# A hybrid decoder step with 64 experts: list rows spread over partitions, expert order signalled earlier, shared outputs stored from another queue

**Profile.** How to read it: one execution, slowest core, us unless ns; L and a number is a source line. 1 busy time by engine, 2 the same in 40 slices (tenths; PEclk the granted TensorE clock), 3 DMA queues, 4 the chain that set the end, 5 groups by cost and what they waited for, 6 DMA issues and landing times.

```text
span 1102.8 us, 13691 instructions
## 1 busy us (share of the span) xinstructions
PE 933.6 (85%) x4773; PEld 440.7 (40%) x4773; DVE 403.8 (37%) x975; ACT 201.2 (18%) x414; POOL 243.5 (22%) x301
## 2 busy tenths in 40 slices
PE   4989987987988898689898887997888979998784
PEld 3564555455534554234333332332323324333231
DVE  5947457857773653123212111111111111111116
ACT  6050031041213121111111110111101111111103
POOL 1910029011300166101111111021111220222013
PEclk9989998998989898889999998998989999999898
DMA  9720220232126117989999999999999999999945
GB/s 326 301 77 1 77 77 0 82 84 77 42 77 230 46 55 272 413 341 376 389 382 382 388 396 383 382 379 375 377 381 389 374 374 378 352 346 385 374 143 225
DMA packets 66422, 289.67 MB, mean 263 GB/s; under 512 B 17291, under 2 KB 18539, under 8 KB 41392
## 3 DMA queue, kind: packets, MB, share of 16 engines
q1 hardware_dynamic: 46016, 252.34, 57.8%
q0 software_dynamic: 13232, 35.04, 12.1%
q10 hardware_dynamic: 7104, 1.40, 0.7%
HBM read 257.14 MB, written 41.18 MB: 270 GB/s over the span
## 4 chain that ended last, share of the span: by engine, by line
PE 45%; issue 31%; DVE 12%; ACT 5%; DMA 4%; POOL 2%; SPq 1%; ACTq 0%; POOLq 0%; DVEq 0%
PE bank L986 22%; PE bank L1928 21%; DVE arena L1576 3%; DVE arena L690 2%; DMA sum_rows<-arena 2%; PE bank L1024 2%; POOL expert_lists L492 2%; ACT arena L1249 1%; ACT arena L1236 1%; DMA qkv_samples<-arena 1%; DVE arena L792 1%; DVE bb L712 1%; DMA arena<-in_x_prompt 1%; DVE arena L1907 1%; ACT arena L542 1%
## 5 line engine op out<-in xcount | busy, mean ns | idle before, releaser
L986 PE MATMUL bank<-arena 128*32 128x512 f32 (+6 forms) x2930 | 538.8, 600 | 91.1 <-issue 54.5
L986 PEld LDWEIGHTS bank<-arena 128*32 128x32 f32 (+3 forms) x2930 | 198.9, 132 | 399.4 <-issue 384.2
L1928 PE MATMUL bank<-arena 128*128 128x512 f32 (+9 forms) x1208 | 309.2, 443 | 33.4 <-ACT arena L1533 9.5
L1928 PEld LDWEIGHTS bank<-arena 128*128 128x128 f32 (+4 forms) x1208 | 172.3, 190 | 163.8 <-issue 128.6
L473 POOL DMA_INDIRECT arena<-h_rows,xs x42 | 43.8, 1042 | 466.3 <-DVE bb L712 442.8
L690 DVE SCALAR_TENSOR_TENSOR arena<-arena,xs,bank 128x256 f32<-128x256 f32 x42 | 27.7, 660 | 316.3 <-issue 276.1
L687 DVE COPY arena<-bank 128x512 f32<-128x512 f32 x41 | 28.4, 692 | 176.2 <-PE bank L986 176.2
L482 POOL DMA_INDIRECT sum_rows<-arena,xs x41 | 64.6, 1575 | 58.9 <-DVE arena L687 31.5
L562 ACT ACTIVATE arena<-bank 128x256 f32<-128x256 f32 x42 | 16.1, 384 | 333.5 <-PE bank L986 308.1
L1576 DVE TENSOR_TENSOR arena<-arena 64x512 f32<-64x512 f32 (+8 forms) x79 | 68.3, 865 | 6.6 <-DMA arena<-o_samples 4.0
L492 POOL DMA_INDIRECT expert_lists<-arena,ncim x40 | 40.1, 1003 | 92.4 <-issue 89.2
(11 more groups left out here) (231 smaller groups left out, 528.6 us busy)
## 6 DMA issues: line engine op xcount, KB each, us to landing
arena<-in_w_gate_e SPq DMA_DIRECT2D x64, 1024.0 KB, 20.7
arena<-in_w_up_e SPq DMA_DIRECT2D x64, 1024.0 KB, 34.2
arena<-in_w_down_e SPq DMA_DIRECT2D x64, 1024.0 KB, 34.4
arena<-in_w_in SPq DMA_DIRECT2D x5, 2048.0 KB, 9.0
expert_lists<-arena SPq DMA_DIRECT2D x1, 8482.5 KB, 28.7
arena<-in_x_prompt SPq DMA_DIRECT2D x8, 512.0 KB, 6.6
arena<-in_w_out SPq DMA_DIRECT2D x2, 2048.0 KB, 8.3
sum_rows<-arena SPq DMA_DIRECT2D x8, 512.0 KB, 25.8
```

What stands on the lines that cost most here:

```text
L986: return nc.tensor.matmul(o, l, r, start=start, stop=stop, skip_group_check=True)
L1928: return nc.tensor.matmul(o, l, r, start=start, stop=stop, skip_group_check=True, **kw)
```

**Starting point.**

| what | value |
|---|---|
| median of three runs | 1104.01 us (1103.61 to 1105.96) |
| the profiled execution's own time | 1104.67 us |
| its span | 1102.8 us |
| busy in the span: TensorE, VectorE, ScalarE, GpSimd | 933.6, 403.8, 201.2, 243.5 us |
| DMA share and rate, 420 to 440 us | 0.89, 344 GB/s |
| DMA share and rate, 440 to 460 us | 1.02, 415 GB/s |
| DMA share and rate, 460 to 480 us | 0.94, 387 GB/s |
| DMA share and rate, 700 to 800 us | 1.02, 379 GB/s |
| DMA share and rate, 1040 to 1060 us | 0.73, 272 GB/s |
| gathers and scatters by GpSimd's queue, whole span | 35.04 of 289.67 MB |
| expert weights, issue to landing (median) | 20.7 us (gate), 34.2 us (up), 34.4 us (down) |
| lists on ScalarE's queue, issue to landing (medians) | 5.4 us (8.1 KB), 6.6 us (16.2 KB), 7.2 us (32.5 KB) |

**Task.**

```python
def moe(h, ...):                          # h: 520 x 1024 rows in all
    scores = sigmoid(h @ w_router)        # 64 experts
    ...                                   # 4 of 8 groups, then the 8 best experts of each row
    gates = ...                           # normalised weights of the 8 chosen
    act = silu(h @ w_gate_e) * (h @ w_up_e) * gates     # 1024 -> 256, for each expert e
    routed = act @ w_down_e                             # 256 -> 1024
    shared = (silu(h @ w_gate_sh) * (h @ w_up_sh)) @ w_down_sh
    return routed + shared
```

**Change tried.** List loads put the rows of a list at other partitions: slot `s` of a list part that is `width` wide now holds row `s % 8 * (width // 8) + s // 8`, so that consecutive rows of a list lie eight partitions apart: slots 0, 8, 16 and so on hold rows 0, 1, 2, and slot 1 goes on with row `width // 8`. Neighbouring parts of one list in a unit become one load. A constant table of row numbers by slot, against which the counts are compared, follows. The router's fifth tile, the counts and the sort move ahead of the last places, ranks and shared products; SyncE and ScalarE wait for `order_known`, which comes after one copy of the order, and no longer for `order_ready` behind all tables. The sort's work buffers lie elsewhere. The shared outputs are stored by ScalarE's queue, each after its own copy, and no longer by SyncE's.

```diff
@@ -133,9 +133,25 @@
 ACCS = make_accumulators()
 
 
+def segments(u):
+
+    parts = []
+    for r, c0, width, first in UNITS[u]:
+        if parts and parts[-1][0] == r and parts[-1][3] + parts[-1][2] == first:
+            parts[-1] = (r, parts[-1][1], parts[-1][2] + width, parts[-1][3])
+        else:
+            parts.append((r, c0, width, first))
+    return parts
+
+
+def list_row(width, slot):
+
+    return slot % 8 * (width // 8) + slot // 8
+
+
 def lists_landed(u):
 
-    return 16 * sum(len(UNITS[w]) for w in range(u % LISTS, u + 1, LISTS))
+    return 16 * sum(len(segments(w)) for w in range(u % LISTS, u + 1, LISTS))
 
 
 def kernel_program(nc, ins, outs):
@@ -218,8 +234,8 @@
 
         fin_sq = [at(SLOT_AT[4] + NT * D, D), at(SLOT_AT[5] + NT * D, D)]
         NSEL = NE + 4 * NU
-        rank_mat, count_mat = arena[0:NE, 384:384 + NSEL], arena[0:NE, 64:192]
-        sel_ranks = arena[0:NE, 704:704 + NSEL]
+        rank_mat, count_mat = arena[0:NE, 43392:43392 + NSEL], arena[0:NE, 43392 + 2 * NSEL:43392 + 2 * NSEL + P]
+        sel_ranks = arena[0:NE, 43392 + NSEL:43392 + 2 * NSEL]
         key_row, key_col, rank_col = arena[0:NE, 192:256], arena[0:NE, 256:257], arena[0:NE, 258:259]
         key_cmp = arena[0:NE, 260:324]
         job_rank = arena[:, 46560 + 192:46560 + 193]
@@ -326,6 +342,7 @@
         TILES = (TE, 0, 1, 2, 3)
         EARLY = (0, TE, 1, 2, 3)
         LATE = (0, 1, TE, 2, 3)
+        PLACED = (1, 2, 3, 5, 8)
 
         def bc(ap, shape):
             return ap.to_broadcast(shape)
@@ -375,10 +392,10 @@
                 act.wait_ge(s("d_meta"), u - META + 1)
             if u >= LISTS:
                 act.wait_ge(s(f"list{u % LISTS}"), lists_landed(u - LISTS))
-            for r, c0, width, first in UNITS[u]:
+            for r, c0, width, first in segments(u):
                 e = act.value_load(order_i[0:1, r:r + 1], min_val=0, max_val=NE - 1)
                 act.dma_start(lists[u % META][c0:c0 + width, :],
-                              tab_list[bass.ds(e, 1), first:first + width, :].rearrange("a c w -> (a c) w")
+                              tab_list[bass.ds(e, 1), first:first + width, :].rearrange("a (n m) w -> m (a n) w", n=8)
                               ).then_inc(s(f"list{u % LISTS}"), 16)
 
         def sync_weights(sp, v_):
@@ -392,7 +409,7 @@
             load_down(sp, slot, e, f"w_d{slot}")
 
         def moe_sync(sp):
-            sp.wait_ge(s("order_ready"), 1)
+            sp.wait_ge(s("order_known"), 1)
             sync_weights(sp, 0)
             sync_weights(sp, 1)
             sp.wait_ge(s("pe_out"), NT)
@@ -404,15 +421,6 @@
             sp.wait_ge(s("st_h2"), 16 * NT)
             sp.wait_ge(s("pe_rt"), NT)
             sync_weights(sp, 4)
-            for n_, i in enumerate(LATE):
-                sp.wait_ge(s("a_sh"), n_ + 1)
-                if i == TE:
-                    for b in range(4):
-                        sp.dma_start(sum_dram[TT + SEQ:2 * TT, 256 * b:256 * b + 256],
-                                     sh_samp[32 * b:32 * b + NS, :]).then_inc(s("st_sh"), 16)
-                else:
-                    sp.dma_start(sum_dram[TT + P * i:TT + P * i + P, :], sh_out[n_]
-                                 ).then_inc(s("st_sh01" if n_ < 2 else "st_sh"), 16)
             sp.wait_ge(s("pe_down"), NT)
             for v_ in range(5, NE):
                 sync_weights(sp, v_)
@@ -623,6 +631,17 @@
                         last = nc.scalar.copy(sh_out[n_][:, 512 * hf:512 * hf + 512], bank[4 + hf][:, :])
                 last.then_inc(s("a_sh"), 1)
 
+            def shared_store(n_):
+                i = LATE[n_]
+                act.wait_ge(s("a_sh"), n_ + 1)
+                if i == TE:
+                    for b in range(4):
+                        act.dma_start(sum_dram[TT + SEQ:2 * TT, 256 * b:256 * b + 256],
+                                      sh_samp[32 * b:32 * b + NS, :]).then_inc(s("st_sh"), 16)
+                else:
+                    act.dma_start(sum_dram[TT + P * i:TT + P * i + P, :], sh_out[n_]
+                                  ).then_inc(s("st_sh01" if n_ < 2 else "st_sh"), 16)
+
             act.wait_ge(s("pe_out"), 1)
             second_norm(0)
             second_norm(1)
@@ -635,24 +654,29 @@
             h2t_evac(2)
             router_tanh(2)
             h2t_evac(3)
+            second_norm(4)
             router_tanh(3)
-            second_norm(4)
-            shared_silu(0)
             h2t_evac(4)
             router_tanh(4)
+            shared_silu(0)
             shared_silu(1)
             shared_copy(0)
             shared_silu(2)
+            shared_store(0)
             shared_copy(1)
             shared_silu(3)
-            act.wait_ge(s("order_ready"), 1)
+            shared_store(1)
+            act.wait_ge(s("order_known"), 1)
             act.wait_ge(s("st_tab"), 16 * NT * TOPK)
             for u in range(LISTS):
                 act_list(act, u)
             shared_copy(2)
             shared_silu(4)
+            shared_store(2)
             shared_copy(3)
+            shared_store(3)
             shared_copy(4)
+            shared_store(4)
             act.wait_ge(s("st_sh01"), 32)
             act_rows(act, 0)
             for u in range(NU):
@@ -753,7 +777,7 @@
                     last = v.tensor_copy(job_mat[a_], bc(col(c), [JOBS, P]))
                 last.then_inc(s("d_tables"), 1)
             else:
-                dve.wait_ge(s("pe_rank"), NT + 3)
+                dve.wait_ge(s("pe_rank"), PLACED[4] + 1)
                 ps = [bank[7][:, 64 * a_:64 * a_ + JOBS] for a_ in range(3)]
                 v.tensor_copy(job_e_i, ps[0])
                 v.tensor_copy(job_row_i, ps[1])
@@ -851,7 +875,7 @@
             def places(n_):
                 i, r_ = LATE[n_], rows_of(n_)
                 t6, best = r_t6[0:r_], r_best[0:r_]
-                dve.wait_ge(s("pe_rank"), n_ + 1)
+                dve.wait_ge(s("pe_rank"), PLACED[n_])
                 seq(tt(t6, bank[7][0:r_, NE * n_:NE * n_ + NE], ebase1[0:r_], ALU.add))
                 seq(tt(t6, t6, maskb[0:r_, i, :], ALU.mult))
                 seq(v.max(best, t6))
@@ -859,7 +883,7 @@
 
             def sort_keys():
                 e_ = slice(0, NE)
-                dve.wait_ge(s("pe_rank"), NT + 1)
+                dve.wait_ge(s("pe_rank"), PLACED[3] - 1)
                 dve.wait_ge(s("st_out"), 16 * 5)
                 v.scalar_tensor_tensor(key_row, bank[0][e_, 0:64], 64.0, rev_row[e_], ALU.mult, ALU.add)
                 v.tensor_copy(count_mat, bc(bank[0][e_, 64:65], [NE, P]))
@@ -869,16 +893,19 @@
                 dve.wait_ge(s("ld_sel"), 16)
                 v.tensor_scalar(rank_mat, sel_ranks, rank_col, None, ALU.is_equal).then_inc(s("d_tables"), 1)
 
-            def sort_tables():
-                dve.wait_ge(s("pe_rank"), NT + 2)
-                v.tensor_copy(order_i, bank[6][:, 320:384])
-                v.tensor_tensor(valid, bank[7][:, 64:64 + NU], unit_row, ALU.is_gt)
-                v.tensor_copy(own_e, bank[7][:, 0:NU])
+            def sort_order():
+                dve.wait_ge(s("pe_rank"), PLACED[3] + 1)
+                v.tensor_copy(order_i, bank[6][:, 320:384]).then_inc(s("order_known"), 1)
                 v.tensor_copy(order_f, bank[6][:, 320:384])
                 seq(v.tensor_copy(cnt_s, bank[6][:, 384:448]))
+
+            def sort_tables():
+                dve.wait_ge(s("pe_rank"), PLACED[3] + 2)
+                v.tensor_tensor(valid, bank[0][:, 64:64 + NU], unit_row, ALU.is_gt)
+                seq(v.tensor_copy(own_e, bank[0][:, 0:NU]))
                 v.tensor_scalar(else_x, valid, -float(FAR), float(FAR), ALU.mult, ALU.add)
                 seq(v.tensor_tensor(else_a, valid, unit_acc, ALU.mult))
-                v.tensor_scalar(else_a, else_a, float(FAR), None, ALU.add).then_inc(s("order_ready"), 1)
+                v.tensor_scalar(else_a, else_a, float(FAR), None, ALU.add)
 
             def shared_product(n_):
                 dve.wait_ge(s("silu_done"), n_ + 1)
@@ -916,12 +943,13 @@
             residual(4)
             places(2)
             route(3)
+            route(4)
+            sort_keys()
+            places(3)
+            sort_order()
+            places(4)
+            sort_tables()
             shared_product(0)
-            route(4)
-            places(3)
-            places(4)
-            sort_keys()
-            sort_tables()
             shared_product(1)
             shared_act(0)
             for b in range(XBUF):
@@ -1110,16 +1138,16 @@
                 out_part(n_, 1)
                 out_part(n_, 0).then_inc(s("pe_out"), 1)
 
-            def sh_up(n_):
+            def sh_up(n_, k0=0, k1=KD):
                 i = LATE[n_]
-                if n_ == 0:
+                if n_ == 0 and k0 == 0:
                     pe.wait_ge(s("w_shared"), 48)
                 if n_ < 2:
                     pe.wait_ge(s("d_x2"), 5 - n_)
-                else:
+                elif k0 == 0:
```

(23 more changed lines are left out.)

**Estimate beforehand.** The prediction took the weight stream, with full DMA engines, to bound the kernel from 424 to about 1,045 us. Head minus 6 and spreading minus 7 gave 1104 - 6 - 7 = 1091 us, between 1077 and 1101 us.

**After the run.** About level: a run takes 0.46% more time than it did.

The changed kernel takes 1110.14 us (median of 10 runs, 1104.85 to 1113.89) against 1104.80 us for the kernel before beside it (10 runs): ratio 1.0046, 95% interval 1.0030 to 1.0062. It is slower by about half a per cent. The profiled execution took 1106.97 us, its span is 1104.8 us.

A forecast was written before the change was run, and what follows sets the result against it.

The forecast's parts named there:

- The head: Head of the units' stage: shared-output stores moved to ScalarE's queue start the first unit about 6 us earlier, refills too: minus 6 us.
- the earlier signal: Head of the units' stage: order of experts signalled at 416 us instead of 420.3; alone it buys little.
- the early stream ran out of slots: Head of the units' stage: fifth and sixth weight loads still wait for the list scatters and the shared expert.
- The spreading: In the 575 us of units: spreading lists evens DMA engines, if neighbouring partitions share one (no row shows it): minus 7 us.
- The share said "full": From 424 to about 1,045 us: DMA engines full, share 1.02 at 379 GB/s between 700 and 800 us.
- The size of the balance: In the 575 us of units: evening the engines' gathers and scatters gains 26 us at most.
- the quarter: In the units: TensorE's 13 us a unit and uneven demand leave perhaps a quarter of 26 us: minus 7 us.
- the sum behind the 26: In the units: fullest engine carried 1.29 times the mean of about 35 of 225 MB, 4.5% more, 26 us at most.

**Why the prediction was wrong.**

**The head was right, its size in part by luck.** I said that the first unit waits for a store of shared outputs behind weights in SyncE's queue, and that moving it brings the units forward by 6 us. The store's landing left the chain (from issue to landing such stores took 25.8 us at the median on SyncE's queue, 9.0 on ScalarE's), the first unit's product came at 474.1 us instead of 480.9, and with the rows put back in order the rest of the change (stores, earlier signal, merged loads) is worth 6.6 us to the whole kernel (1103.5 to 1096.9 us, ratio 0.9932). Of the 6.8 us, 4.2 are the earlier start (470.75 to 466.56 us); 2.6 came with the clock: the first unit's 32 matmuls had taken 9.74 us after an idle wait of 7.9 us, with a mean granted clock of 0.74 from 460 to 480 us, and took 7.09 us at 1.00. I had not seen that part. The low stretch is not gone: with the change it lies earlier, 0.74 from 440 to 460 us (0.91 before), behind an idle wait of 7.5 us and under the shared expert's matmuls. I also put the earlier signal at 416 us (it came at 410) and said that it buys little alone; no run tried it alone, but the sixth weight load was issued at 464.9 us against 464.6 before, so the early stream ran out of slots as I said.

**The spreading had the wrong sign, and this is the cause of the slower time.** I supposed that eight neighbouring partitions share a DMA engine, said that no row shows it, and still booked 7 us of gain as the likeliest case. That is the step that failed. With the spreading alone (and the merged loads that come with it) the kernel took 1113.0 us against 1103.5: it cost 9.5 us (ratio 1.0086), more than the head's 6.6; on top of the rest of the change it cost 13.2 us (1096.9 to 1110.1). The gain failed to come because the map from partitions to engines was wrong. Spreading by fours instead of eights (consecutive rows four slots apart) takes the whole change from 1110 to 1075 us, by twos to 1085, and rows in order to 1097. I worked out the fullest engine's rows for maps in which an engine serves eight neighbours, every sixteenth partition, or partitions by fours; only those by fours put the four times in order. Spread by eights, a list part that is not full leaves the last slot of every eight empty, then the one before it, and so on. Where engines serve partitions by fours, these slots all belong to every second engine, so eight engines carry 321 to 335 of the rows and the other eight 166 to 208, where the mean is 260. With rows in order the empty slots also pile up on a few engines (the fullest has 330, the emptiest 144), but only four have over 310. So spreading by eights evened nothing out: 335 rows on the fullest engine against 330. Spread by fours, one slot of each engine's four empties first: 282 at most.

The Trainium skill has this map ("DMA: Bandwidth & Descriptors", "The descriptor swizzle"): engine = 8 * (partition >> 6) + ((partition >> 2) & 7) for a transfer to 128 partitions. It does not speak of gathers with skipped rows there; the four times agree with it by exclusion of neighbours and of every sixteenth, but as well with fours dealt to all 16 engines in turn, and no trace here names a packet's engine.

That the fullest engines hold up the rest is read from rates and packet times: the weights are the bulk of what moves, and between 700 and 900 us the DMA engines moved 379 GB/s before, 367 with eights, 378 in order, 387 by twos and 390 by fours, always at a share of 1.01 to 1.03. In the same stretch fewer than 16 packets were under way, so that at least one of 16 engines was idle, in 9.7% of the time with eights, 7.6% in order, 2.2% by twos and 0.0% by fours. The share said "full" in all of them, and I took it for proof that only bytes count; it adds up packets that overlap, and so can hide an idle engine.

**The size of the balance came near by luck.** I put it at 26 us at most, for a perfect balance of engines that serve eight neighbours, of which TensorE and the uneven demand would leave a quarter. Spreading by fours gave 22 us against rows in order (1096.9 to 1075.0), so the quarter failed as well. But the sum behind the 26 was no upper bound: where engines serve partitions by fours, the fullest goes from 330 rows to 282, and the same sum, 48/260 of 35 in 225 MB over 575 us, gives an estimate of 16.5 us, less than was measured. Between the first unit and the last the kernel with fours needs 572.5 us, with rows in order 594.4.

**A cost that I left out.** The spread list loads take ScalarE's queue longer to issue (12.81 us for the first seven, 7.79 with rows in order) and by their packets ran on about half the engines. The fullest engine's rows, 335 against 330, don't explain the 13.2 us between eights and rows in order. With fours and every load cut into short ones the kernel took 1092.3 us and not 1075.0; 10.6 us of that were lost before the first unit and 4.2 from the first unit to the last. In the change itself the first unit is 1.2 us later than with rows in order (474.1, 472.9), and from the first unit to the last it took 6.3 us longer (600.7, 594.4). That eight engines are full, and not four, would explain the fallen rate, which short loads left at 390 GB/s between 700 and 900 us, with fewer than 16 packets in 0.9% of the time; but 4.2 us for the loads' form would also cover most of the 6.3. No run separates the two, so how the loss divides between them stays open; that the spreading is its cause does not. The Trainium skill says of loads from this queue that they use the largest number of engines up to 16 that divides the slowest dimensions of both patterns ("DMA: Bandwidth & Descriptors", "Why a DMA increments its semaphore by 16 and not by 1"); the 16.0 and 9.0 packets a load, before and with the spreading by eights, agree with that.

**Left open.** In the profiled execution 3 us more went behind the last unit (30.0 against 27.0), partly in single operations of VectorE (an addition on 8 rows took 2.78 us there, 1.21 before); no run shows why. With the spreading alone that stretch took 27.1 us, with rows in order 27.7 and with fours 29.1, so it does not go with the spreading.

**What to carry to other kernels.**

Where a gather or scatter skips rows, work out which DMA engine each partition belongs to before placing the empty slots, and try two placements that differ only there: here one number, 4 for 8, was worth 35 us of 1110. A mean DMA share of 1.0 does not tell that all engines do useful work at their rate; look at the bytes a second in the same stretch. And give a store that someone waits for a queue that has no megabytes of prefetch ahead of it.

**What the runs showed of the hardware that I had not expected.**

The issue time of a list load on ScalarE's queue goes with its form, not with its bytes: in the view of the list tile the median load took 323 ns to issue before, and 1127 ns for spreads by eights, 358 with rows in order, 620 by fours, 690 in loads of 32 slots. In the changed kernel a load of 128 rows, 16 long in its outer dimension, took 0.58 us, and one of 64 rows, 8 long, 1.11 us. And here TensorE paid for a wait again behind it: the first unit's 32 matmuls took 9.74 us before, behind an idle wait of 7.9 us, and 7.09 us after, behind one of 1.6 us, with a granted clock of 0.74 (a mean over both levels, 1.2 and 2.4 GHz) and 1.00 from 460 to 480 us.
